# A decoder layer with 64 experts: the second block of the down product in split operands, with its low part made by GpSimd

## The chip, the cores and the metric

The kernel runs on one core of a Trainium2 chip. The metric is the device time of one execution in microseconds (us), as the median of several runs of the same program.

## What is computed

One layer of a decoder for 512 tokens of width 1024. A token mixer (a gated linear recurrence, a state-space model, gates and an output projection) comes first, then a layer norm, then a routed mixture of experts. The change lies in the experts:

```python
for c in range(N_EXPERTS // EXPERT_CHUNK):
    sl = slice(c * EXPERT_CHUNK, (c + 1) * EXPERT_CHUNK)
    g = jnp.einsum('td,edf->tef', xt, w_gate[sl])
    u = jnp.einsum('td,edf->tef', xt, w_up[sl])
    hdn = jax.nn.silu(g) * u * combine[:, sl, None]
    y = y + jnp.einsum('tef,efd->td', hdn, w_down[sl])
```

There are 64 experts with a hidden width of 256; each token goes to 8 of them. For each expert the down product contracts the 256 hidden values, in two blocks of 128, with a weight of 256x1024. Everything is f32.

## The kernel before, in words

**Split operands.** TensorE multiplies f32r operands (a shorter f32) in one pass, and plain f32 slower. Most large products are therefore made of split operands: a value is a high part, its copy rounded to f32r by ScalarE, and a low part, the difference, made by VectorE or GpSimd (POOL). `mm3` (L724) sums three products: high by high, high by low, low by high. In the experts gate_up (L1091) is made so, and the first of the two blocks of the down product (L1118). The second block is one plain f32 product (L1119), of `heT` and the raw weight; the trace shows it as two records.

**The experts.** An expert has a tile of up to 96 rows. Per expert there are three weight loads of 1 MB (gate, up, down; four buffers each), a gather of the rows of x1 from memory, and a scatter that adds the outputs to the accumulator in memory. The engines each run their own program in order and meet by semaphores. The loop is unrolled by four; `u` is the expert within it.

- TensorE (`expert`, L1122): gate_up(e), turning the rows of e+1 (x_turn), down(e-1), turning the hidden values of e (hid_turn). down(e-1) waits for the weight, its low part, the hidden parts and the y copies of the expert before.
- ScalarE (L1404): gate_up_high(e+1) in four parts, silu(e), rows_high(e+1), down_high(e), half of the y copy of e-1, hid_high(e).
- VectorE (L2068): gate_up_low(e+1) in four parts, the hidden product of e, rows_low(e+1), the low part of the first down block of e (L2077), the other half of the y copy of e-1 (L2066), the hidden parts of e (L2082 and L2083).
- POOL (L699): waits until the rows of e are turned, gathers the rows of e+4 (an index copy at L657, then the DMA at L660), then `add_expert(e-1)`: waits for both halves of the y copy, for the landing of the scatter before, scatters (L674) and copies the next index (L667). `yb` has two buffers, the gathered rows four.
- SP (L550): loads gate and up of e+4 once gate_up(e) is done, down of e+4 once down(e) is done.

Operations recorded at L1184 are ScalarE's, at L1473 and L1479 VectorE's, whatever tile they work on: these are lines of helpers. L600 is POOL's subtraction in the first half of the kernel, for weights of the token mixer; L725 to L727 are the three products of `mm3`; L732 are transpositions, among them hid_turn and x_turn.

The lines of `add_expert` and POOL's loop show the order around the change:

```python
with pool.Fori(1, E // 4 - 1) as i:
    for u in range(4):
        pool.wait_ge(S["xT_e_put"], 4 * i + (u + 1))
        gather(4 * i + (4 + u), u, 4 * i + (4 + u))
        add_expert(i, u - 1)
```

Of the kernel before, what the change touches and what calls it, by code (L numbers as in the profile page):

```python
# [26 lines left out]
D = 1024  # L27
# [46 lines left out]
def decoder_layer(nc, A, out):  # L74
# [9 lines left out]
    with ctx:  # L84
# [19 lines left out]
        def at(off, cols, rows_=P):  # L104
            assert off + cols <= COLS, (off, cols)
            return arena[0:rows_, off:off + cols]
# [8 lines left out]
        def part(name, off, n, width):  # L115

            assert off % 8 == 0 and off + n * width <= COLS
            t = nc.alloc_sbuf_tensor_at(name, (P, n * width), f32r, offset=arena_at + 4 * off)
            return t[:, :].rearrange("p (k t) -> p k t", k=n)
# [152 lines left out]
        gu_hi = [part(f"gate_up_high{n}", o, 2, w)[:, :, 0:KD * F].rearrange("p w (k f) -> p w k f", k=KD)  # L272
                 for n, (o, w) in enumerate(((x_off, KD * F), (b1 + 8192, sg_off - b1 - 8192)))]
        gu_lo = [part(f"gate_up_low{n}", o, 2 * KD, F) for n, o in enumerate(gu_at)]
        heT = [at(b1 + 10240 + 512 * n, SL) for n in range(2)]
        heT_hi = [part(f"hidden_high{n}", b1 + 10336 + 512 * n, 1, SL)[:, 0] for n in range(2)]
        heT_lo = [part(f"hidden_low{n}", b1 + 10432 + 512 * n, 1, SL)[:, 0] for n in range(2)]
        dn_hi = [part(f"down_high{n}", o, 1, D)[:, 0] for n, o in enumerate((sg_off + 4 * D, m_off))]
        dn_lo = [part(f"down_low{n}", o, 1, D)[:, 0] for n, o in enumerate(dn_at)]
        hid_e = [at(tail + 5632 + n * F, F, SL) for n in range(2)]  # L280
        ohT = at(b1 + 10240, F).rearrange("p (k s) -> p k s", k=2)
        yb = [at(late + 8192 + n * D, D, SL) for n in range(2)]
# [9 lines left out]
        def te(off, n=E):  # L292
# [36 lines left out]
        s_x = [sem(f"x_tile_loaded{t}") for t in range(TT)]  # L329
        names = """ple_val b_loaded v_split rows_added col_seen sc_col  acc_stored slot_col  U2_turned b_val  rows_loaded s5_loaded bc_loaded wu_high wu_low const_ready xT_put rows_put rows_kept  # L330
            bc_put bc_kept u_put u_kept u_stored dar_ready polar_ready
            powers_ready powers_put powers_kept lru_c_ready
            high_ready low_ready w_high w_split K_kept u2_loaded bd_loaded bd_zeroed U_put U_kept xproj_put conv_begun conv_done
            R_ready RT_put RT_kept gproj_put g_kept Q_ready K_put K_ready k_stored M_loaded S_put h_ready
            gates_put gates_kept decay_ready square_ready ix_ready mult2_ready mult_ready lru_done
# [4 lines left out]
            picks_ready table_put table_kept tokT_put idx_ready ple_put pg_biased pg_sig ple_done  # L340
            sh_put sh_silu sh_hid sh_hT_put sh_hT sh_y_put sh_done texp_ready 
            xT_e_put xT_e_high xT_e_low g_e_put silu_e hid_e hT_e_put hT_e_kept y_e_put y_e_act y_e_dve
             hT_e_high dn_e_high dn_e_low
             gu_e_high gu_e_low
             o_w         o_y_kept o_put o_act o_dve 
            over_done out_ready out_stored""".split()
# [235 lines left out]
        def _(pool):  # L582
# [72 lines left out]
            def gather(e, u, n):  # L655

                nc.gpsimd.tensor_copy(idxcol[:, u:u + 1].bitcast(i32), idxT[:, bass.ds(e, 1)].bitcast(i32)).then_inc(S["slot_col"], 1)  # L657
                pool.wait_ge(S["slot_col"], n + 1)
                pool.sem_inc(S["col_seen"], 1)
                nc.gpsimd.indirect_dma_start(  # L660
                    out=xg[u], out_offset=None, in_=x1_dram,
                    in_offset=bass.IndirectOffsetOnAxis(ap=idxcol[:, u:u + 1].bitcast(u32), axis=0),
                    bounds_check=T - 1, oob_is_err=False).then_inc(s_gath[u], 16)
# [21 lines left out]
            def add_expert(i, u, more=True):  # L685
                pool.wait_ge(S["y_e_act"], 4 * i + u + 1)
                pool.wait_ge(S["y_e_dve"], 4 * i + u + 1)
                add_rows(u % 2, u % 2, 4 * i + u)
                if more:
                    rows_col((u + 1) % 2, 4 * i + (u + 1))  # L690

            for u in range(4):
                pool.wait_ge(S["xT_e_put"], u + 1)
                gather(4 + u, u, 4 + u)
                if u == 1:
                    pool.wait_ge(S["acc_stored"], 16 * TT)
                if u:
                    add_expert(0, u - 1)
            with pool.Fori(1, E // 4 - 1) as i:  # L699
                for u in range(4):  # L700
                    pool.wait_ge(S["xT_e_put"], 4 * i + (u + 1))
                    gather(4 * i + (4 + u), u, 4 * i + (4 + u))
                    add_expert(i, u - 1)
            for u in range(E - 4, E):
                add_expert(0, u - 1)
            add_expert(0, E - 1, more=False)
            n_over = pool.value_load(novi[0:1, 0:1].bitcast(i32), min_val=0, max_val=OV)
            with pool.If(n_over > 0):
# [21 lines left out]
        def _(pe):  # L730
# [106 lines left out]
            for b in range(NB):  # L837
# [14 lines left out]
                    last.then_inc(S["gproj_put"], 1)  # L852

                if b == 0:
                    pe.wait_ge(S["powers_kept"], 1)
                g_proj(0)

                pe.wait_ge(S["U2_turned"], b + 1)
# [251 lines left out]
            def down(i, u):  # L1110
                pe.wait_ge(s_wdn[u % 4], 16 * i + 16 * (u // 4 + 1))
                pe.wait_ge(S["dn_e_low"], 4 * i + u + 1)
                pe.wait_ge(S["hT_e_kept"], 4 * i + u + 1)
                wait(pe, S["y_e_act"], 4 * i + u)
                wait(pe, S["y_e_dve"], 4 * i + u)
                for hf in range(2):
                    hs = slice(hf * 512, (hf + 1) * 512)
                    mm3(banks[5 + hf][0:SL, :], heT_hi[u % 2], heT_lo[u % 2], dn_hi[u % 2][:, hs], dn_lo[u % 4][:, hs], True, False)  # L1118
                    last = mm(banks[5 + hf][0:SL, :], heT[u % 2], dn[u % 4][:, 1, hs], start=False, stop=True)  # L1119
                last.then_inc(S["y_e_put"], 1)  # L1120

            def expert(i, u, more=True):  # L1122
# [59 lines left out]
        def _(act):  # L1182
# [205 lines left out]
            def down_high(i, u):  # L1388
                act.wait_ge(s_wdn[u % 4], 16 * i + 16 * (u // 4 + 1))
                wait(act, S["y_e_put"], 4 * i + u - 1)  # L1390
                if isinstance(i, int) and i == 0 and u == 1:
                    act.wait_ge(S["acc_stored"], 16 * TT)
                f(dn_hi[u % 2], dn[u % 4][:, 0], ACT.Copy).then_inc(S["dn_e_high"], 1)

            def hid_high(i, u):
                act.wait_ge(S["hT_e_put"], 4 * i + u + 1)
                f(heT_hi[u % 2], banks[4][:, 0:SL], ACT.Copy).then_inc(S["hT_e_high"], 1)

            def y_kept(i, u):
                wait(act, S["rows_added"], 64 * i + 16 * (u - 1))  # L1400
# [65 lines left out]
        def _(dve):  # L1466
# [5 lines left out]
            def tt(out_, a, b_, op):  # L1472
                return V_.tensor_tensor(out_, a, b_, op)  # L1473
# [139 lines left out]
            V_.memset(pw[:, 0, 0, :], 1.0)  # L1613
            V_.memset(pw[:, 0, 1, :], 0.0)
            d()
            dve.sem_inc(S["powers_kept"], 1)

            dve.wait_ge(S["bc_kept"], 4)
            zr, zi = bc(misc[:, 0, :], 2, GP), bc(misc[:, 1, :], 2, GP)
# [448 lines left out]
            def expert(i, u, more=True):  # L2068
                if more:
                    gate_up_low(i, u + 1)  # L2070
                dve.wait_ge(S["silu_e"], 4 * i + u + 1)
                stt(hid_e[u % 2], hid_e[u % 2], gateT[:, bass.ds(4 * i + u, 1)],
                    banks[2 + u % 2][0:SL, F:2 * F], ALU.mult, ALU.mult).then_inc(S["hid_e"], 1)
                if more:
                    rows_low(i, u + 1)
                dve.wait_ge(S["dn_e_high"], 4 * i + u + 1)
                tt(dn_lo[u % 4], dn[u % 4][:, 0], dn_hi[u % 2].bitcast(f32), ALU.subtract).then_inc(S["dn_e_low"], 1)  # L2077
                if not isinstance(i, int) or u >= 1:
                    y_kept(i, u - 1)
                wait(dve, S["y_e_put"], 4 * i + u - 1)  # L2080
                dve.wait_ge(S["hT_e_high"], 4 * i + u + 1)
                V_.tensor_copy(heT[u % 2], banks[4][:, SL:2 * SL])  # L2082
                tt(heT_lo[u % 2], banks[4][:, 0:SL], heT_hi[u % 2].bitcast(f32), ALU.subtract).then_inc(S["hT_e_kept"], 1)  # L2083

            sh_hid(0)
            sh_hid(1)
# [75 lines left out]
```

## Time and profile before

| what | value |
|---|---|
| runs | 1419.01, 1420.51 and 1417.1 us; median 1419.01 |
| span of the profiled execution | 1416.3 us, 19603 instructions |
| TensorE busy | 1365.2 us (96%) |
| VectorE busy | 973.6 us (69%) |
| ScalarE busy | 702.7 us (50%) |
| POOL busy | 466.9 us (33%) |
| mean granted clock of TensorE | 0.987 |
| DMA, mean over the span | 223 GB/s |

The span runs from the first to the last instruction of the one profiled execution; the page gives no other time for that execution, so its span is what the prediction is summed against, and the runs lie within 0.8 to 4.2 us of it. A busy share is a mean over the whole span, in which the experts are the second half, from about 745 us on. An engine counts as busy while its records last, and TensorE's records overlap, as their ends are modelled. Behind the sign <- a row names what ended the idle time in front of an instruction.

### The profile page before, as it was taken

How to read it: one execution, taken by the hardware profiler on the slowest of the kernel's cores; microseconds unless marked ns; L12 is line 12 of the kernel's file. 1: busy time of each engine (PE TensorE's matmuls, PEld its weight loads, DVE VectorE, ACT ScalarE, POOL GpSimd, SP SyncE). 2: the span in 40 equal slices, each digit the busy share in tenths (PEclk: the TensorE clock that was granted, in tenths of full speed). 3: DMA queues.
4: the chain of work that ended last, by engine and by line, in shares of the span. 5: the costliest groups of instructions: out<-in, count | busy, mean ns of one | idle time of the engine just before them, and what ended most of it. 6: DMA issues, size and time to landing. Idle time of an engine off the chain costs nothing.

```text
span 1416.3 us, 19603 instructions
## 1 busy us (share of the span) xinstructions
PE 1365.2 (96%) x6615; PEld 979.4 (69%) x6615; DVE 973.6 (69%) x1437; ACT 702.7 (50%) x1006; POOL 466.9 (33%) x359
## 2 busy tenths in 40 slices
PE   7999999999999999999999999999999999999991
PEld 6777877767788888874646666666666666666660
DVE  6989898977211112649537888887877787887874
ACT  5246474658122223110024666676766666676652
POOL 0004142325344453000001333434344565554430
PEclk9999999999999999999999999999999999999996
DMA  9044454343223335650068999999999999999974
GB/s 261 16 126 78 89 100 80 85 68 97 82 84 98 103 97 183 247 208 1 5 232 327 353 365 359 370 360 372 360 373 365 372 372 373 367 368 373 367 248 137
DMA packets 140919, 315.82 MB, mean 223 GB/s; under 512 B 18129, under 2 KB 99713, under 8 KB 115457
## 3 DMA queue, kind: packets, MB, share of 16 engines
q1 hardware_dynamic: 126528, 281.50, 56.9%
q0 software_dynamic: 14336, 33.59, 9.9%
q8 instruction: 35, 0.57, 0.2%
q14 instruction: 20, 0.16, 0.0%
HBM read 297.27 MB, written 34.54 MB: 234 GB/s over the span
## 4 chain that ended last, share of the span: by engine, by line
PE 71%; DMA 12%; DVE 8%; issue 3%; ACT 2%; DVEq 2%; POOL 1%; SPq 1%; ACTq 0%; POOLq 0%
PE bank L725 17%; PE bank L727 16%; PE bank L726 16%; DMA gate_up<-moe_w_up_in 11%; PE bank L1119 5%; PE bank L732 5%; PE bank L906 3%; DVE arena L1473 3%; PE bank L984 2%; DVEq L1470 2%; DVE arena L1479 1%; PE bank L1004 1%; ACT gate_up_high L1184 1%; PE bank L1078 1%; ACT arena L1184 1%
## 5 line engine op out<-in xcount | busy, mean ns | idle before, releaser
L1473 DVE TENSOR_TENSOR gate_up_low<-gate_up,gate_up_high 128x1024 fp32r<-128x1024 f32 x256 | 296.4, 1220 | 95.0 <-ACT gate_up_high L1184 95.0
L1184 ACT ACTIVATE gate_up_high<-gate_up 128x1024 fp32r<-128x1024 f32 x256 | 249.7, 1049 | 91.2 <-DMA gate_up<-moe_w_up_in 91.1
L1184 ACT ACTIVATE arena<-bank 96x512 f32<-96x512 f32 (+5 forms) x244 | 128.8, 554 | 235.4 <-PE bank L727 113.2
L674 POOL DMA_INDIRECT acc_dram<-arena x64 | 116.5, 1821 | 303.0 <-DMA acc_dram<-arena 271.0
L725 PE MATMUL bank<-gate_up_high,rows_high 128*96 128x512 f32 x512 | 206.1, 403 | 4.4 <-DVE rows_low L1473 3.9
L1473 DVE TENSOR_TENSOR arena<-arena 128x512 f32<-128x512 f32 (+11 forms) x300 | 195.7, 687 | 15.9 <-ACT arena L1184 3.2
L727 PE MATMUL bank<-gate_up_high,rows_low 128*96 128x512 f32 x512 | 202.6, 396 | 0.0
L726 PE MATMUL bank<-gate_up_low,rows_high 128*96 128x512 f32 x512 | 200.9, 392 | 0.0
L732 PEld LDWEIGHTS bank<-arena 96*128 96x128 f32 (+5 forms) x1001 | 127.0, 186 | 57.4 <-issue 39.1
L600 POOL TENSOR_TENSOR wb_low<-arena,wb_high 128x1024 fp32r<-128x1024 f32 (+1 forms) x38 | 100.1, 2637 | 152.4 <-ACT wb_high L1184 152.4
L732 PE MATMUL bank<-arena 96*128 96x96 f32 (+5 forms) x1001 | 127.9, 265 | 10.3 <-DMA arena<-x_in 7.1
L657 POOL COPY arena<-arena 96x1 int32 (+1 forms) x64 | 89.0, 1391 | 128.0 <-DVEq L1470 81.4
L1119 PE MATMUL bank<-down,arena 128*96 128x512 f32 x256 | 130.6, 592 | 0.0
L1184 ACT ACTIVATE wb_high<-arena 128x1024 fp32r<-128x1024 f32 (+1 forms) x40 | 45.8, 1145 | 149.9 <-DMA arena<-w_glu_in 84.0
L1184 ACT ACTIVATE arena<-arena 128x512 f32<-128x512 f32 (+5 forms) x66 | 43.7, 692 | 143.1 <-DVE arena L1473 80.5
L725 PEld LDWEIGHTS bank<-gate_up_high,rows_high 128*96 128x96 f32 x512 | 83.8, 164 | 38.7 <-DVE rows_low L1473 5.7
L1479 DVE SCALAR_TENSOR_TENSOR arena<-bank,arena 128x511 f32<-128x511 f32 (+3 forms) x44 | 32.3, 747 | 111.4 <-PE bank L727 109.1
L727 PEld LDWEIGHTS bank<-gate_up_high,rows_low 128*96 128x96 f32 x512 | 82.5, 161 | 36.1
L660 POOL DMA_INDIRECT arena<-x_dram,arena x64 | 87.4, 1366 | 56.0 <-POOL arena L657 36.8
L726 PEld LDWEIGHTS bank<-gate_up_low,rows_high 128*96 128x96 f32 x512 | 82.9, 162 | 32.3 <-issue 0.3
L1473 DVE TENSOR_TENSOR down_low<-down,down_high 128x1024 fp32r<-128x1024 f32 x64 | 77.8, 1215 | 5.7 <-ACT down_high L1184 5.3
L725 PE MATMUL bank<-down_high,hidden_high 128*96 128x512 f32 x128 | 79.8, 623 | 1.4 <-DVE hidden_low L1473 1.4
(173 smaller groups left out, 2589.2 us busy)
## 6 DMA issues: line engine op xcount, KB each, us to landing
gate_up<-moe_w_gate_in SPq DMA_DIRECT2D x64, 1024.0 KB
gate_up<-moe_w_up_in SPq DMA_DIRECT2D x64, 1024.0 KB
down<-moe_w_down_in SPq DMA_DIRECT2D x64, 1024.0 KB
arena<-w_in_in SPq DMA_DIRECT2D x40, 512.0 KB, 4.1
arena<-w_glu_in SPq DMA_DIRECT2D x16, 512.0 KB, 3.9
arena<-w_lru_out_in SPq DMA_DIRECT2D x8, 768.0 KB, 4.8
arena<-x_in SPq DMA_DIRECT2D x8, 512.0 KB, 5.3
wu<-w_in_in SPq DMA_DIRECT2D x8, 512.0 KB, 7.8
```

Of the source, the lines that this page charges most:

```text
L600: nc.gpsimd.tensor_tensor(lo, w, hi.bitcast(f32), ALU.subtract).then_inc(S["w_split"], 1)
L657: nc.gpsimd.tensor_copy(idxcol[:, u:u + 1].bitcast(i32), idxT[:, bass.ds(e, 1)].bitcast(i32)).then_inc(S["slot_col"], 1)
L660: nc.gpsimd.indirect_dma_start(out=xg[u], out_offset=None, in_=x1_dram, in_offset=bass.IndirectOffsetOnAxis(ap=idxcol[:, u:u + 1].bitcast( ...
L674: nc.gpsimd.indirect_dma_start(out=acc_dram, out_offset=bass.IndirectOffsetOnAxis(ap=idxcol[:, 4 + c:5 + c].bitcast(u32), axis=0), in_=yb[ ...
L725: mm(dst, w_hi, v_hi, start=start, stop=False)
L726: mm(dst, w_hi, v_lo, start=False, stop=False)
L727: return mm(dst, w_lo, v_hi, start=False, stop=stop)
L732: return nc.tensor.transpose(dst, src, ident[0:n, 0:n])
L1119: last = mm(banks[5 + hf][0:SL, :], heT[u % 2], dn[u % 4][:, 1, hs], start=False, stop=True)
L1184: return nc.scalar.activation(out_, in_, func, **kw)
L1473: return V_.tensor_tensor(out_, a, b_, op)
L1479: return V_.scalar_tensor_tensor(out_, a, s, b_, op0, op1)
```

## The change

- The second block of the down product is made of split operands too: `down` calls `mm3` for both blocks, twelve products in place of six split and two plain ones.
- ScalarE makes the high parts of both weight blocks, in two instructions per expert, and the high part of both hidden blocks in one. VectorE makes the low part of the first weight block as before, and the low part of both hidden blocks in one instruction; its plain copy of the second hidden block goes.
- POOL makes the low part of the second weight block (`down_low2`), in place in the weight's buffer. In its program this stands behind the gather and ahead of `add_expert`. TensorE's `down` waits for it.
- The high part of the second block lies, for even experts, in the space of the accumulator, so ScalarE waits for the stored accumulator one expert earlier.
- The semaphore `powers_kept` goes; its waiter waits for a second count of `powers_ready`, which VectorE raises at the same place.

```diff
@@ -272,11 +272,11 @@
         gu_hi = [part(f"gate_up_high{n}", o, 2, w)[:, :, 0:KD * F].rearrange("p w (k f) -> p w k f", k=KD)
                  for n, (o, w) in enumerate(((x_off, KD * F), (b1 + 8192, sg_off - b1 - 8192)))]
         gu_lo = [part(f"gate_up_low{n}", o, 2 * KD, F) for n, o in enumerate(gu_at)]
-        heT = [at(b1 + 10240 + 512 * n, SL) for n in range(2)]
-        heT_hi = [part(f"hidden_high{n}", b1 + 10336 + 512 * n, 1, SL)[:, 0] for n in range(2)]
-        heT_lo = [part(f"hidden_low{n}", b1 + 10432 + 512 * n, 1, SL)[:, 0] for n in range(2)]
-        dn_hi = [part(f"down_high{n}", o, 1, D)[:, 0] for n, o in enumerate((sg_off + 4 * D, m_off))]
-        dn_lo = [part(f"down_low{n}", o, 1, D)[:, 0] for n, o in enumerate(dn_at)]
+        heT_hi = [part(f"hidden_high{n}", b1 + 10240 + 512 * n, 2, SL) for n in range(2)]
+        heT_lo = [part(f"hidden_low{n}", b1 + 10432 + 512 * n, 2, SL) for n in range(2)]
+        dn_hi = [[part(f"down_high{n}{k}", o, 1, D)[:, 0] for k, o in enumerate(os)]
+                 for n, os in enumerate(((sg_off + 4 * D, m_off + D), (m_off, m_off + 2 * D)))]
+        dn_lo = [part(f"down_low{n}", o, 2, D) for n, o in enumerate(dn_at)]
         hid_e = [at(tail + 5632 + n * F, F, SL) for n in range(2)]
         ohT = at(b1 + 10240, F).rearrange("p (k s) -> p k s", k=2)
         yb = [at(late + 8192 + n * D, D, SL) for n in range(2)]
@@ -329,7 +329,7 @@
         s_x = [sem(f"x_tile_loaded{t}") for t in range(TT)]
         names = """ple_val b_loaded v_split rows_added col_seen sc_col  acc_stored slot_col  U2_turned b_val  rows_loaded s5_loaded bc_loaded wu_high wu_low const_ready xT_put rows_put rows_kept
             bc_put bc_kept u_put u_kept u_stored dar_ready polar_ready
-            powers_ready powers_put powers_kept lru_c_ready
+            powers_ready powers_put lru_c_ready
             high_ready low_ready w_high w_split K_kept u2_loaded bd_loaded bd_zeroed U_put U_kept xproj_put conv_begun conv_done
             R_ready RT_put RT_kept gproj_put g_kept Q_ready K_put K_ready k_stored M_loaded S_put h_ready
             gates_put gates_kept decay_ready square_ready ix_ready mult2_ready mult_ready lru_done
@@ -340,7 +340,7 @@
             picks_ready table_put table_kept tokT_put idx_ready ple_put pg_biased pg_sig ple_done
             sh_put sh_silu sh_hid sh_hT_put sh_hT sh_y_put sh_done texp_ready 
             xT_e_put xT_e_high xT_e_low g_e_put silu_e hid_e hT_e_put hT_e_kept y_e_put y_e_act y_e_dve
-             hT_e_high dn_e_high dn_e_low
+             hT_e_high dn_e_high dn_e_low dn_e_low2
              gu_e_high gu_e_low
              o_w         o_y_kept o_put o_act o_dve 
             over_done out_ready out_stored""".split()
@@ -689,20 +689,30 @@
                 if more:
                     rows_col((u + 1) % 2, 4 * i + (u + 1))
 
+            def down_low2(i, u):
+
+                pool.wait_ge(S["dn_e_high"], 8 * i + 2 * (u + 1))
+                nc.gpsimd.tensor_tensor(dn_lo[u % 4][:, 1], dn[u % 4][:, 1], dn_hi[u % 2][1].bitcast(f32),
+                                        ALU.subtract).then_inc(S["dn_e_low2"], 1)
+
             for u in range(4):
                 pool.wait_ge(S["xT_e_put"], u + 1)
                 gather(4 + u, u, 4 + u)
                 if u == 1:
                     pool.wait_ge(S["acc_stored"], 16 * TT)
                 if u:
+                    down_low2(0, u - 1)
                     add_expert(0, u - 1)
             with pool.Fori(1, E // 4 - 1) as i:
                 for u in range(4):
                     pool.wait_ge(S["xT_e_put"], 4 * i + (u + 1))
                     gather(4 * i + (4 + u), u, 4 * i + (4 + u))
+                    down_low2(i, u - 1)
                     add_expert(i, u - 1)
             for u in range(E - 4, E):
+                down_low2(0, u - 1)
                 add_expert(0, u - 1)
+            down_low2(0, E - 1)
             add_expert(0, E - 1, more=False)
             n_over = pool.value_load(novi[0:1, 0:1].bitcast(i32), min_val=0, max_val=OV)
             with pool.If(n_over > 0):
@@ -852,7 +862,7 @@
                     last.then_inc(S["gproj_put"], 1)
 
                 if b == 0:
-                    pe.wait_ge(S["powers_kept"], 1)
+                    pe.wait_ge(S["powers_ready"], 2)
                 g_proj(0)
 
                 pe.wait_ge(S["U2_turned"], b + 1)
@@ -1110,13 +1120,15 @@
             def down(i, u):
                 pe.wait_ge(s_wdn[u % 4], 16 * i + 16 * (u // 4 + 1))
                 pe.wait_ge(S["dn_e_low"], 4 * i + u + 1)
+                pe.wait_ge(S["dn_e_low2"], 4 * i + u + 1)
                 pe.wait_ge(S["hT_e_kept"], 4 * i + u + 1)
                 wait(pe, S["y_e_act"], 4 * i + u)
                 wait(pe, S["y_e_dve"], 4 * i + u)
                 for hf in range(2):
                     hs = slice(hf * 512, (hf + 1) * 512)
-                    mm3(banks[5 + hf][0:SL, :], heT_hi[u % 2], heT_lo[u % 2], dn_hi[u % 2][:, hs], dn_lo[u % 4][:, hs], True, False)
-                    last = mm(banks[5 + hf][0:SL, :], heT[u % 2], dn[u % 4][:, 1, hs], start=False, stop=True)
+                    for k in range(2):
+                        last = mm3(banks[5 + hf][0:SL, :], heT_hi[u % 2][:, k], heT_lo[u % 2][:, k], dn_hi[u % 2][k][:, hs],
+                                   dn_lo[u % 4][:, k, hs], k == 0, k == 1)
                 last.then_inc(S["y_e_put"], 1)
 
             def expert(i, u, more=True):
@@ -1388,13 +1400,14 @@
             def down_high(i, u):
                 act.wait_ge(s_wdn[u % 4], 16 * i + 16 * (u // 4 + 1))
                 wait(act, S["y_e_put"], 4 * i + u - 1)
-                if isinstance(i, int) and i == 0 and u == 1:
+                if isinstance(i, int) and i == 0 and u == 0:
                     act.wait_ge(S["acc_stored"], 16 * TT)
-                f(dn_hi[u % 2], dn[u % 4][:, 0], ACT.Copy).then_inc(S["dn_e_high"], 1)
+                for k in range(2):
+                    f(dn_hi[u % 2][k], dn[u % 4][:, k], ACT.Copy).then_inc(S["dn_e_high"], 1)
 
             def hid_high(i, u):
                 act.wait_ge(S["hT_e_put"], 4 * i + u + 1)
-                f(heT_hi[u % 2], banks[4][:, 0:SL], ACT.Copy).then_inc(S["hT_e_high"], 1)
+                f(heT_hi[u % 2], banks[4][:, 0:2 * SL].rearrange("p (k x) -> p k x", k=2), ACT.Copy).then_inc(S["hT_e_high"], 1)
 
             def y_kept(i, u):
                 wait(act, S["rows_added"], 64 * i + 16 * (u - 1))
@@ -1613,7 +1626,7 @@
             V_.memset(pw[:, 0, 0, :], 1.0)
             V_.memset(pw[:, 0, 1, :], 0.0)
             d()
-            dve.sem_inc(S["powers_kept"], 1)
+            dve.sem_inc(S["powers_ready"], 1)
 
             dve.wait_ge(S["bc_kept"], 4)
             zr, zi = bc(misc[:, 0, :], 2, GP), bc(misc[:, 1, :], 2, GP)
@@ -2073,14 +2086,14 @@
                     banks[2 + u % 2][0:SL, F:2 * F], ALU.mult, ALU.mult).then_inc(S["hid_e"], 1)
                 if more:
                     rows_low(i, u + 1)
-                dve.wait_ge(S["dn_e_high"], 4 * i + u + 1)
-                tt(dn_lo[u % 4], dn[u % 4][:, 0], dn_hi[u % 2].bitcast(f32), ALU.subtract).then_inc(S["dn_e_low"], 1)
+                dve.wait_ge(S["dn_e_high"], 8 * i + 2 * u + 1)
+                tt(dn_lo[u % 4][:, 0], dn[u % 4][:, 0], dn_hi[u % 2][0].bitcast(f32), ALU.subtract).then_inc(S["dn_e_low"], 1)
                 if not isinstance(i, int) or u >= 1:
                     y_kept(i, u - 1)
                 wait(dve, S["y_e_put"], 4 * i + u - 1)
                 dve.wait_ge(S["hT_e_high"], 4 * i + u + 1)
-                V_.tensor_copy(heT[u % 2], banks[4][:, SL:2 * SL])
-                tt(heT_lo[u % 2], banks[4][:, 0:SL], heT_hi[u % 2].bitcast(f32), ALU.subtract).then_inc(S["hT_e_kept"], 1)
+                tt(heT_lo[u % 2], banks[4][:, 0:2 * SL].rearrange("p (k x) -> p k x", k=2), heT_hi[u % 2].bitcast(f32),
+                   ALU.subtract).then_inc(S["hT_e_kept"], 1)
 
             sh_hid(0)
             sh_hid(1)
```

## Rows read from the trace of the kernel before

**Rows 1.** Window in the loop: length, PE, PEld, DVE, ACT, POOL busy; clock; DMA; GB/s.
```profile
1150.00:1200.00 50.00, 50.00 (x226) 33.91 (x225) 40.51 (x58) 33.18 (x50) 29.64 (x20) 1.00 1.02 373
```

**Rows 2.** Waits from 700 to 1380 us: in total, times, longest.
```profile
ACT gate_up_high L1184 <- DMA gate_up<-moe_w_up_in: 91.1, 49, 3.3
...
ACT arena L1184 <- PE bank L1119: 74.8, 61, 1.4
...
POOL acc_dram L674 <- DMA acc_dram<-arena: 267.4, 58, 7.6
```

**Rows 3.** Timeline of one late expert: start, length in us, engine, line, operation.
```profile
964.67 0.45 PE L725 MATMUL bank<-down_high,hidden_high 128*96 128x512 f32 x1
...
966.97 1.02 PE L1119 MATMUL bank<-down,arena 128*96 128x512 f32 x2
...
967.83 0.37 PE L732 MATMUL bank<-arena 96*128 96x96 f32 x2
...
970.44 1.00 POOL L660 DMA_INDIRECT arena<-x_dram,arena  x1 [0.88 <-DVE arena L2066]
...
976.17 2.08 POOL L674 DMA_INDIRECT acc_dram<-arena  x1 [4.73 <-DMA acc_dram<-arena]
```

**Rows 4.** Timeline of the first two experts.
```profile
772.97 0.37 PE L732 MATMUL bank<-arena 96*128 96x96 f32 x2
...
773.17 0.69 DVE L2066 COPY arena<-bank 96x512 f32<-96x512 f32 x1
...
774.86 1.50 POOL L674 DMA_INDIRECT acc_dram<-arena  x1 [11.09 <-issue]
...
774.89 4.63 DVE L1473 TENSOR_TENSOR gate_up_low<-gate_up,gate_up_high 128x1024 fp32r<-128x1024 f32 x4 [0.53 <-ACT gate_up_high L1184]
...
776.11 2.31 POOL L657 COPY arena<-arena 96x1 int32<-96x1 int32 x1
...
779.30 1.10 POOL L660 DMA_INDIRECT arena<-x_dram,arena  x1 [0.89 <-POOL arena L657]
...
782.72 0.36 PE L732 MATMUL bank<-arena 96*128 96x96 f32 x2
...
784.88 2.30 POOL L674 DMA_INDIRECT acc_dram<-arena  x1 [4.48 <-issue]
...
790.15 1.00 POOL L660 DMA_INDIRECT arena<-x_dram,arena  x1 [0.86 <-POOL arena L657]
```

**Rows 5.** By line and shape: count | busy, mean ns | idle before.
```profile
L600 POOL TENSOR_TENSOR wb_low<-arena,wb_high 128x1024 fp32r<-128x1024 f32 x31 | 75.6, 2442 | 121.9 <-ACT wb_high L1184 121.9
...
L600 POOL TENSOR_TENSOR wa_low<-arena,wa_high 128x1024 fp32r<-128x1024 f32 x12 | 30.1, 2522 | 126.5 <-ACT wa_high L1184 126.5
...
L1184 ACT ACTIVATE down_high<-down 128x1024 fp32r<-128x1024 f32 x63 | 66.7, 1058 | 0.0
```

**Rows 6.** Timeline of POOL ahead of the loop, one index copy.
```profile
744.50 0.18 POOL L657 COPY arena<-arena 96x1 int32<-96x1 int32 x1 [31.39 <-PE bank L732]
```

**Rows 7.** Timeline of POOL, the shortest and the longest of 58 rounds.
```profile
877.25 1.44 POOL L674 DMA_INDIRECT acc_dram<-arena  x1 [5.86 <-DMA acc_dram<-arena]
...
879.90 1.23 POOL L660 DMA_INDIRECT arena<-x_dram,arena  x1 [0.89 <-POOL arena L657]
...
1231.79 2.28 POOL L674 DMA_INDIRECT acc_dram<-arena  x1 [3.83 <-DMA acc_dram<-arena]
...
1237.07 2.42 POOL L660 DMA_INDIRECT arena<-x_dram,arena  x1 [0.89 <-POOL arena L657]
```

**Rows 8.** Timeline, from the end of the last round with a gather to the last scatter.
```profile
1346.01 0.36 PE L732 MATMUL bank<-arena 96*128 96x96 f32 x2
...
1391.04 1.42 POOL L674 DMA_INDIRECT acc_dram<-arena  x1 [3.54 <-DMA acc_dram<-arena]
```

**Rows 9.** DMA issues: KB where known, median us from issue to landing.
```profile
acc_dram<-arena POOLq DMA_INDIRECT x64, 9.0
```

**Rows 10.** Windows near the end, columns as in rows 1.
```profile
1386.00:1393.00 7.00, 3.13 (x10) 1.32 (x9) 0.69 (x1) 1.88 (x2) 2.92 (x3) 1.00 0.23 32
```

## The prediction, made before the result was known

> **What bounds the kernel now.** I read the busy shares first, then the windows of the loop over the 64 experts, then the waits in it, then the timeline of single experts. In the window [rows 1] TensorE is busy for all of 50.00 us, but so are the DMA engines: a share of 1.02, at 373 GB/s. The waits say which of the two leads: ScalarE stands before gate_up_high 49 times, 91.1 us in all, because weights have not landed [rows 2]. The loads are issued four experts ahead, so a transfer that is late at such a distance means a full pipe. From the end of the first expert's down product at 772.97 to the end of the 59th at 1346.01 [rows 4, 8] there are 58 rounds in 573.04 us: **9.88 us per expert**, set by the DMA stream, with TensorE only just keeping up.
>
> The reader should also see where POOL stands. It has no bearing on TensorE now, and it runs late: 267.4 us of waits for the landing of the scatter before [rows 2]. In [rows 3] a down product ends at 967.83, but its rows are scattered at 976.17, after a gather at 970.44. That lateness costs nothing today, because only buffers of gathered rows and of outputs hang on POOL, two and four experts deep.
>
> **The change, part by part.** *TensorE.* For each half the plain f32 product (the two records of L1119) becomes three products of split parts. In [rows 3] the plain one lasts from 966.97 to the next work on TensorE at 967.83, 0.86 us. From 964.67 to 966.97 lie six split products and one plain one, so a split product takes (2.30 - 0.86) / 6 = 0.24 us. Down was 3.16 us and becomes 12 x 0.24 = 2.88: 0.28 less per expert, 18 us over 64, if TensorE set the pace.
>
> *ScalarE* gets a second down_high, 1.06 us [rows 5], and a hidden_high of twice the width. The cover is its present wait before the y copy, 74.8 us over 61 experts, 1.2 us each [rows 2]; without that cover it would cost 64 us. *VectorE* loses the copy of the plain half and doubles hidden_low: nothing either way, behind its wait for ScalarE. That down_high of expert 0 rather than 1 waits for the stored accumulator is a start-up matter: I take 1 us, 0 to 3. The semaphore that is replaced by a second count of powers_ready costs nothing: the same engine raises it at the same place.
>
> *POOL* gets one subtraction of 128x1024 per expert. Alike ones at L600 take 2.44 and 2.52 us [rows 5]; I take 2.5. As work that is 160 us over 64 experts, or 12.5 in a window of 50 where POOL has 20 to spare [rows 1], and looks free. **It is the place that matters.** POOL's order is now: scatter(e-2), index copies, gather(e+4), subtraction(e-1), scatter(e-1). TensorE's down(e-1) waits for subtraction(e-1). Scatter(e-2) waits for the y copies of down(e-2). So each down product now waits for POOL to go through scatter, copies, gather and subtraction after the previous down product: a ring through three engines, once per expert. What is queued behind the waiting down product on TensorE is the transposition of the hidden rows and the next gate_up, so they all wait too, and behind g_e_put and y_e_put wait SP's loads.
>
> The ring, step by step, from the first two experts, where POOL is not yet late and the ring can be read directly [rows 4]:
> - End of down to start of scatter: 772.97 to 774.86, 1.89 us, and 782.72 to 784.88, 2.16 us (the y copy begins at 773.17 and takes 0.69; the rest is POOL's own start). Mean 2.02.
> - Start of scatter to end of gather: 774.86 to 780.40, 5.54 us, and 784.88 to 791.15, 6.27 us. Mean 5.90. Over the 58 rounds it runs from 3.88 to 7.70 [rows 7]. I stay with the first two rounds, because there scatter follows its y copy at once and gate_up_low begins with it, as it will in the ring.
> - Subtraction: 2.5 us. The next POOL record can begin before the one before it ends: the index copy of 776.11 starts 0.25 us before the scatter's record ends, behind another copy. I take off 0.4, as the ends of such records are not exact; nothing to 0.5.
> - Hand-over to TensorE: not shown for this pair; the nearest is TensorE to VectorE, 772.97 to 773.17, 0.2 us. Bounds 0 and 0.4.
> - Down: 2.88 us.
>
> Sum: 2.02 + 5.90 + 2.5 - 0.4 + 0.2 + 2.88 = 13.1; I take **13.0 us** per round, 3.12 over the present 9.88, and over 58 rounds 181 us. The shortest the rows allow is 1.89 + 3.88 + 2.44 - 0.5 + 0 + 2.88 = 10.6 us. The longest is 2.16 + 7.70 + 2.52 + 0.4 + 2.88 and one VectorE instruction to wait for, 4.63 / 4 = 1.16 us [rows 4], together 16.8. Both exceed 9.88. The landing of the scatter before, 9.0 us in the median [rows 9], has time within 13. The DMA stream has slack then, and TensorE stands about 3 us in each round.
>
> *The end.* The last five experts have no gather. From 1346.01 to the last scatter at 1391.04 there are now 45.03 us [rows 8]. In the ring a round without gather costs 2.02 + about 2.4 for scatter and index copy (1.25 to 3.56, by the start and end of the copy at 776.11, less the scatter's start) + 2.5 + 0.2 + 2.88 = 10.0. Five of them and the way to the last scatter give 50 + 2 = 52, 7 us more.
>
> Total: 181 + 7 + 1 = 189 us on a span of 1416.3, 1605. The median of the runs shown is 2.7 us above that span, so **1608 us**.
>
> What POOL's subtraction does to VectorE stands apart. An index copy of 96x1 takes 0.18 us ahead of the loop [rows 6] and 2.31 beside gate_up_low [rows 4], and it ends where one of the four subtractions in that row ends: 774.89 + 3 x 1.16 = 778.4. So POOL can be held until a VectorE instruction is over. The Trainium skill (GPSIMD Engine Reference, Key points) says the two engines share their SBUF interfaces, with contention where a VectorE instruction has two SBUF inputs, as gate_up_low has. By that rule alone the subtraction could meet it as well, and the ring would be the longer one of the rival below.
>
> **The rivals.** *Hidden after all (not slower).* POOL's idle time takes the work, and the DMA stream still sets 9.88 us. For it: the DMA share of 1.02, and POOL's waits. It holds only if the ring closes in 9.88; the shortest sum of the rows is 10.6, so some step would have to be much faster than any row shows. Time: 1419, same. *TensorE set the pace and is relieved.* 18 us less, 1401. For it: 50.00 of 50 us busy; against: the waits for weights, and the ring stands in the way all the same. *Short ring*: rounds of 10.6 to 11.5 us, as in POOL's quick rounds, 1 to 5 us at the end: 1461 to 1518. *Contended ring*: subtraction and copies meet VectorE every time, 14.4 to 16.8 us a round, with the end 10 to 20 us longer; at 15.2 it is 309 + 17 us, 1745. For it: 7.70 as a row that exists. Against: at the time of the subtraction VectorE is through with gate_up_low, which ends 4.6 us after the scatter starts [rows 4]. I add nothing for TensorE's clock: in a window where it is busy for 3.13 of 7 us the granted clock is still 1.00 [rows 10].
>
> **How the numbers follow.** Forecast (ring of 11.5 to 14.4 us, 1520 to 1690): 0.80. Contended ring: 0.09. Short ring: 0.06. Same: 0.03. Faster: 0.02. The range 1520 to 1690 is the forecast's own, from the spread of scatter to gather, and leaves out 2 in 10. Slower by over 0.2% (2.8 us, about what a measurement of this kernel can tell from no change): 0.95.
>
> **What would show it.** Right: TensorE's wait before L725's down product is put down to POOL's subtraction, some 3 us per expert; the waits of ScalarE for weights and of POOL for the scatter before are nearly gone; DMA share in the loop falls to about 0.78; down takes 2.9 us. Each step has its row: scatter to gather near 5.9, subtraction near 2.5. Wrong: a DMA share still near 1, rounds below 10 us, or a subtraction that begins before the scatter of the expert before.

## The result and the profile after

The changed kernel takes 1735.82 us against 1419.51 for the kernel before: a ratio of 1.2238, 95% interval 1.2223 to 1.2253. Slower was forecast, but 1735.82 lies above the range of 1520 to 1690. The span is 1733.9 us, 317.6 more.

First the busy shares of the changed kernel (engine, us, share of the span, instructions), then a window in its loop with the columns of [rows 1].

```profile
PE 1470.3 (85%) x6743; PEld 1072.8 (62%) x6743; DVE 1071.7 (62%) x1373; ACT 771.0 (44%) x1070; POOL 641.4 (37%) x423
```

```profile
1000.00:1200.00 200.00, 153.55 (x617) 108.83 (x616) 129.46 (x135) 104.47 (x149) 97.83 (x68) 0.85 0.69 245
```

No engine is the bound any more. TensorE is busy for 153.55 of 200 us, POOL for less than half, and the DMA share is 0.69 where it was 1.02. A loop in which everybody waits asks for the waits. These are three of the longest of the changed kernel from 700 to 1690 us, as in [rows 2].

```profile
POOL acc_dram L674 <- issue: 388.9, 56, 7.8
...
DVE arena L2079 <- PE bank L737: 238.6, 59, 4.7
...
PE bank L735 <- issue: 209.3, 59, 4.4
```

The waits of [rows 2] for the scatter before are not among the long ones, and ScalarE's for weights are down to 0.3 us, as the page's group of costliest instructions shows (count, busy us, mean ns, idle time before):

```profile
L1196 ACT ACTIVATE gate_up_high<-gate_up 128x1024 fp32r<-128x1024 f32 x256 | 249.4, 1052 | 0.3 <-DMA gate_up<-moe_w_up_in 0.3
```

In their place TensorE stands 59 times ahead of the first down product, VectorE stands 59 times for the end of down, and POOL 56 times ahead of its scatter. The label "issue" hides whom TensorE and POOL wait for; it takes the timeline of one expert to see it.

```profile
1047.92 2.30 POOL L657 COPY arena<-arena 96x1 int32 x1
...
1051.11 1.10 POOL L660 DMA_INDIRECT arena<-x_dram,arena  x1 [0.89 <-POOL arena L657]
...
1052.23 2.37 POOL L695 TENSOR_TENSOR down_low<-down,down_high 128x1024 fp32r<-128x1024 f32 x1
...
1053.33 2.37 DVE L1486 TENSOR_TENSOR down_low<-down,down_high 128x1024 fp32r<-128x1024 f32 x1 [0.31 <-ACT down_high L1196]
...
1054.81 0.71 PE L735 MATMUL bank<-down_high,hidden_high 128*96 128x512 f32 x1 [3.37 <-issue]
...
1055.32 0.63 PE L736 MATMUL bank<-down_low,hidden_high 128*96 128x512 f32 x1
...
1055.75 0.63 PE L737 MATMUL bank<-down_high,hidden_low 128*96 128x512 f32 x1
...
1058.58 0.40 PE L736 MATMUL bank<-down_low,hidden_high 128*96 128x512 f32 x1
...
1058.82 0.40 PE L737 MATMUL bank<-down_high,hidden_low 128*96 128x512 f32 x1
...
1059.33 0.69 DVE L2079 COPY arena<-bank 96x512 f32<-96x512 f32 x1 [3.63 <-PE bank L737]
...
1061.20 2.46 POOL L674 DMA_INDIRECT acc_dram<-arena  x1 [6.60 <-issue]
```

Read it down the page. POOL gathers, and the subtraction begins 0.02 us after the gather's end. It ends at 1054.60; TensorE begins down at 1054.81. VectorE copies the output, and POOL scatters at 1061.20 to begin the next round. This is the ring. The second thing to see is the distance between the products: 0.43 us from 1055.32 to 1055.75, and 0.24 from 1058.58 to 1058.82. The granted clock (the column behind POOL's) in short windows of the same stretch says why.

```profile
1051.60:1054.00 2.40, 0.00 (x0) 0.00 (x0) 1.81 (x4) 2.40 (x4) 2.38 (x2) 1.00 1.05 329
1054.80:1056.80 2.00, 1.99 (x5) 1.40 (x6) 0.90 (x1) 0.00 (x0) 0.00 (x0) 0.50 0.64 250
1056.80:1059.00 2.20, 2.20 (x8) 1.46 (x8) 0.00 (x0) 0.00 (x0) 0.00 (x0) 0.75 0.00 0
```

TensorE stands idle in the first window, still at a granted 1.00 (2.4 GHz); when it starts again the grant is 0.50 (1.2 GHz), and it comes back while down runs. The Trainium skill (TensorE: Matmul & The Clock Gate, Part 1: The HAM clock gate) says that an idle array falls to half its clock and that activity brings it back; the 0.43 and 0.24 us of these rows agree with a factor near two.

Over the 58 rounds with a gather, from the end of one down to the end of the next, the steps are these (worked out from the timeline's records, in us; forecast from the prediction):

```
step                             forecast  mean   shortest  longest
end of down to start of scatter    2.02    2.06    1.76     3.21
scatter to end of gather           5.90    5.78    5.43     6.44
records that overlap / gap        -0.40    0.02    0.01     0.03
subtraction                        2.50    2.37    2.36     2.38
hand-over to TensorE               0.20    0.18    0.09     0.24
down                               2.88    4.68    4.22     5.21
round                             13.0    15.09   14.34    16.43
```

The rounds run from 774.15 to 1649.46 us, 875.31 us, where they took 573.04: 302.3 us more. The way from there to the last scatter is 59.1 us against 45.0, 14.0 more, and the first round begins 1.2 us later: 317.5, the whole difference.

### The profile page after: what moved, and what is told of

Read it like the earlier page. It is cut to its first block, busy times and chain, and to the rows that moved or that the text cites. A ratio compares the mean times of both kernels' runs of the same rounds, so it can differ in the third digit from the quotient of the medians.

```text
span 1733.9 us, 20044 instructions
## 1 busy us (share of the span) xinstructions
PE 1470.3 (85%) x6743; PEld 1072.8 (62%) x6743; DVE 1071.7 (62%) x1373; ACT 771.0 (44%) x1070; POOL 641.4 (37%) x423
## 4 chain that ended last, share of the span: by engine, by line
PE 76%; issue 13%; DVE 6%; DVEq 2%; ACT 1%; DMA 1%; POOL 1%; ACTq 0%; SPq 0%; POOLq 0%
PE bank L735 21%; PE bank L737 20%; PE bank L736 20%; PE bank L742 5%; PE bank L916 3%; DVE arena L1486 2%; PE bank L994 2%; DVEq L1483 2%; PE bank L1014 1%; DVE arena L1492 1%; PE bank L1088 1%; DVE lru_low L1486 1%; PE bank L930 1%; PE bank L924 1%; PE bank L1006 1%
## 5 line engine op out<-in xcount | busy, mean ns | idle before, releaser
L735 PE MATMUL bank<-down_high,hidden_high 128*96 128x512 f32 x256 | 153.1, 598 | 215.7 <-issue 210.1
L1486 DVE TENSOR_TENSOR gate_up_low<-gate_up,gate_up_high 128x1024 fp32r<-128x1024 f32 x256 | 302.9, 1245 | 32.7 <-ACT gate_up_high L1196 32.7
L735 PEld LDWEIGHTS bank<-down_high,hidden_high 128*96 128x96 f32 x256 | 62.3, 243 | 249.3 <-issue 225.1
L2079 DVE COPY arena<-bank 96x512 f32<-96x512 f32 x64 | 43.9, 686 | 249.5 <-PE bank L737 249.5
L657 POOL COPY arena<-arena 96x1 int32 (+1 forms) x64 | 134.6, 2103 | 128.0 <-DVEq L1483 81.4
L1486 DVE TENSOR_TENSOR down_low<-down,down_high 128x1024 fp32r<-128x1024 f32 x64 | 157.8, 2466 | 19.0 <-ACT down_high L1196 19.0
L695 POOL TENSOR_TENSOR down_low<-down,down_high 128x1024 fp32r<-128x1024 f32 x64 | 153.5, 2399 | 2.1 <-ACT down_high L1196 0.9
L736 PE MATMUL bank<-down_low,hidden_high 128*96 128x512 f32 x256 | 143.8, 562 | 0.0
L737 PE MATMUL bank<-down_high,hidden_low 128*96 128x512 f32 x256 | 142.6, 557 | 0.0
L1196 ACT ACTIVATE down_high<-down 128x1024 fp32r<-128x1024 f32 x128 | 128.2, 1058 | 0.0
```

The costliest lines, as they stand in the source:

```text
L695: nc.gpsimd.tensor_tensor(dn_lo[u % 4][:, 1], dn[u % 4][:, 1], dn_hi[u % 2][1].bitcast(f32), ALU.subtract).then_inc(S["dn_e_low2"], 1)
L735: mm(dst, w_hi, v_hi, start=start, stop=False)
L736: mm(dst, w_hi, v_lo, start=False, stop=False)
L737: return mm(dst, w_lo, v_hi, start=False, stop=stop)
L1196: return nc.scalar.activation(out_, in_, func, **kw)
L2079: V_.tensor_copy(yb[u % 2][:, 512:1024], banks[6][0:SL, :]).then_inc(S["y_e_dve"], 1)
```

## The experiments

Four theories were set against each other. *Ring*: the order on POOL closes a round through three engines, and its whole length is paid. *Clock*, on top of it: down is long because the clock falls in TensorE's wait. The rivals: *contention*, that subtractions on POOL and VectorE hold each other up wherever they stand, and *slow split products*, that twelve split products take 4.7 us for reasons of their own. All ratios are to the kernel before, run on the same chip. Of each edit the lines in the loop are shown; the turns unrolled ahead of it and behind it change alike.

**The low part one expert ahead (e1).** POOL subtracts for e, and not for e-1, ahead of the scatter of e-1.

```diff
                     gather(4 * i + (4 + u), u, 4 * i + (4 + u))
-                    down_low2(i, u - 1)
+                    down_low2(i, u)
                     add_expert(i, u - 1)
```

> POOL makes the low part of expert e, not of e-1, between the gather and the scatter of e-1; nothing else differs from the changed kernel. Ring theory (the place of the subtraction closes a ring of 15.1 us through POOL, TensorE and the y copies once per expert): now the ring spans two experts, so it asks for only about 7.5 us per expert and the DMA stream sets the pace again: 9.9 to 10.5 us per expert, 1415 to 1455 us. Contention theory (POOL's subtraction and VectorE's exclude each other, wherever they stand): VectorE's 8.3 us per expert become about 10.7 with 2.4 of standing still, so 1470 to 1500 us. Theory of slow split products (down is 4.7 us long because of its operands, not of a clock): TensorE needs 11.5 us per expert, 1510 us.

1440.99 us, ratio 1.0167 (1.0137 to 1.0197), 10.16 us per round. The same instructions in nearly the same place, one expert earlier, give back 295 of the 316 us. Ring holds; slow split products (1510 us) falls, and so does contention in the size it forecast (1470 and more). Some 22 us over the kernel before are left, and the profiled execution, with 1432.91 us the fastest of the four, shows where to look. VectorE's group of gate_up_low from 780 to 1350 us takes 1481 ns in place of 1220. And the time is not lost evenly: 52 of the 58 rounds take 9.63 us in the mean, six take 12.7 to 16.1. In each of the six POOL's gather or its subtraction lasts 5.2 to 7.7 us beside VectorE, TensorE waits 2.2 to 3.3 us ahead of down, and in five of them down runs in part at the lower clock. The group, and one of the six rounds from the timeline:

```profile
L1485 DVE TENSOR_TENSOR gate_up_low<-gate_up,gate_up_high 128x1024 fp32r<-128x1024 f32 x225 | 320.2, 1481 | 21.1 <-ACT gate_up_high L1195 21.0
```

```profile
976.75 7.72 POOL L660 DMA_INDIRECT arena<-x_dram,arena  x1 [0.87 <-POOL arena L657]
...
978.98 4.61 DVE L1485 TENSOR_TENSOR gate_up_low<-gate_up,gate_up_high 128x1024 fp32r<-128x1024 f32 x4
...
987.07 0.64 PE L734 MATMUL bank<-down_high,hidden_high 128*96 128x512 f32 x1 [3.29 <-issue]
```

**The second low part on VectorE (e2).** `down_low2` goes from POOL; VectorE does the same subtraction behind its own.

```diff
+                dve.wait_ge(S["dn_e_high"], 8 * i + 2 * u + 2)
+                tt(dn_lo[u % 4][:, 1], dn[u % 4][:, 1], dn_hi[u % 2][1].bitcast(f32), ALU.subtract).then_inc(S["dn_e_low2"], 1)
```

> VectorE makes the second low part too, behind the first; POOL has gather and scatter alone, as in the kernel before. All twelve products stay. Ring theory: no ring, VectorE 9.6 us per expert, hidden behind the DMA stream at 9.9: 1415 to 1450 us. Contention theory: the same, as no engine but VectorE subtracts. Theory of slow split products: 1510 us.

1418.70 us, ratio 0.9997 (0.9987 to 1.0007). The split products cost nothing and bring nothing: the loop moves at the pace of the DMA stream, 9.87 us per round against 9.88. ScalarE's second down_high and its earlier wait for the accumulator are in this kernel too, so they cost nothing either. A window of this kernel, columns as in [rows 1]; the DMA share is 1.02 as before:

```profile
1000.00:1200.00 200.00, 193.99 (x927) 140.30 (x926) 182.95 (x223) 155.15 (x224) 94.30 (x83) 1.00 1.02 369
```

**TensorE kept busy in its wait (e3).** Four plain products of constants ahead of down.

```diff
             def down(i, u):
+                for _ in range(4):
+                    mm(banks[7][0:SL, :], ident[:, 0:SL], lnp[:, 2, 0:512], start=True, stop=True)
```

> Ahead of the wait for the low part, TensorE multiplies constants into an unused bank four times (plain f32, 0.86 us each), which fills its wait of 3.4 to 4.3 us; the output does not change. Clock theory (down takes 4.7 us because the granted clock fell while TensorE waited): down takes 2.9 us, a round 13.3 us, 1736 - 58 x 1.8 = 1630 us (1615 to 1655). Theory of slow split products: down stays at 4.7 us, 1736 us or a little more.

1633.49 us, ratio 1.1506 (1.1483 to 1.1529). More work, 102 us less than the changed kernel. Down takes 2.83 us (2.81 to 2.85 over all rounds), a round 13.23, and all other steps are within 0.02 of the table above. A window of this kernel, columns as in [rows 1]:

```profile
1000.00:1200.00 200.00, 196.63 (x819) 123.61 (x818) 146.30 (x151) 116.41 (x166) 109.58 (x75) 1.00 0.78 276
```

The clock is 1.00 throughout, and the DMA share is the 0.78 that the prediction named for rounds of 13 us. Clock holds, and this is its size.

**The subtraction ahead of the gather (e4).**

```diff
+                    down_low2(i, u - 1)
                     pool.wait_ge(S["xT_e_put"], 4 * i + (u + 1))
                     gather(4 * i + (4 + u), u, 4 * i + (4 + u))
-                    down_low2(i, u - 1)
                     add_expert(i, u - 1)
```

> POOL subtracts ahead of the gather, behind the scatter and its index copy. Ring theory: the ring loses the second copy and the gather, 2.4 to 3.4 of the 5.8 us, so a round takes about 12 us, 1540 to 1600 us, less if TensorE's clock recovers with the shorter wait. Contention theory: as many subtractions beside as many, 1700 us or more.

1621.10 us, ratio 1.1418 (1.1393 to 1.1444): in the right direction, but less than expected. The timeline of this kernel, two rounds in a row:

```profile
1105.65 1.45 POOL L674 DMA_INDIRECT acc_dram<-arena  x1 [4.47 <-issue]
1105.69 7.34 DVE L1487 TENSOR_TENSOR gate_up_low<-gate_up,gate_up_high 128x1024 fp32r<-128x1024 f32 x4 [0.52 <-ACT gate_up_high L1197]
...
1106.92 2.74 POOL L695 TENSOR_TENSOR down_low<-down,down_high 128x1024 fp32r<-128x1024 f32 x1
...
1117.14 5.07 POOL L674 DMA_INDIRECT acc_dram<-arena  x1 [4.36 <-issue]
...
1121.89 2.83 POOL L695 TENSOR_TENSOR down_low<-down,down_high 128x1024 fp32r<-128x1024 f32 x1
```

In the first round the ring is short, but the subtraction stands beside VectorE's four, which take 7.34 us in place of 4.63 [rows 4]. VectorE is then late, and its next four stand beside the scatter, which takes 5.07 us in place of 1.45. So it goes on in pairs: one round takes 9.97 us in the mean, the next 16.16, and in that one TensorE waits 3.8 us ahead of down, which then takes 4.87 us, most of it at the lower clock. The saving of one round is spent in the other. Neither theory alone gave this number: the ring is there, the two engines hold each other up where they meet, and the price of the clock is paid in every second round.

**A spare subtraction in the kernel before (e5).** POOL subtracts constants into unused space between gather and scatter; nobody waits.

```diff
                     gather(4 * i + (4 + u), u, 4 * i + (4 + u))
+                    spare(u)
                     add_expert(i, u - 1)
```

> The kernel before, with one more subtraction of 128x1024 per expert on POOL between gather and scatter, of constants into unused space; nobody waits for it. Ring theory: without a waiter there is no ring, the subtraction goes into POOL's wait for the scatter before, 1417 to 1435 us. Contention theory (each subtraction on POOL takes its 2.4 us from VectorE's): VectorE's 8.1 us per expert become 10.5, past the DMA stream's 9.9, so 1450 to 1480 us or more.

1435.51 us, ratio 1.0117 (1.0102 to 1.0132), just past the upper end of what the ring theory said. So without a waiter a subtraction costs 17 us and not 316, but it is not free. About half of it lies behind the 58 rounds, on the way to the last scatter (53.8 us, 45.0 in the kernel before).

**The spare subtraction in the changed kernel (e6)**, ahead of the one that down waits for.

```diff
                     gather(4 * i + (4 + u), u, 4 * i + (4 + u))
+                    spare()
                     down_low2(i, u - 1)
```

> The changed kernel with that spare subtraction too, ahead of the one that down waits for. Ring theory: every microsecond in the ring counts in full, so 63 x 2.4 = 150 us more, 1880 to 1900 us, and somewhat above where the longer wait lowers the clock for longer (up to 5.2 us for every down: 1930). Contention theory: VectorE stands idle for a third of a round of 15 us, a second subtraction finds room, under 1780 us.

1869.76 us, ratio 1.3176 (1.3150 to 1.3201): 134 us more for 64 subtractions, a little under the expected 144 to 164. A round is 17.16 us, 2.07 more; down stays at 4.65, and scatter to gather is 0.18 shorter. POOL's part of one round, from the timeline:

```profile
1107.64 1.45 POOL L674 DMA_INDIRECT acc_dram<-arena  x1 [6.87 <-issue]
...
1112.06 1.13 POOL L660 DMA_INDIRECT arena<-x_dram,arena  x1 [0.87 <-POOL arena L657]
...
1113.21 2.37 POOL L704 TENSOR_TENSOR arena<-arena 128x1024 f32<-128x1024 f32 x1
...
1115.52 2.34 POOL L695 TENSOR_TENSOR down_low<-down,down_high 128x1024 fp32r<-128x1024 f32 x1
```

What stands in the ring is paid nearly in full, and the contention theory's 1780 is out.

**A narrow subtraction (e7).** POOL subtracts 64 of the 1024 columns; the product that would read the low part of the second block reads that of the first.

```diff
-                nc.gpsimd.tensor_tensor(dn_lo[u % 4][:, 1], dn[u % 4][:, 1], dn_hi[u % 2][1].bitcast(f32),
+                nc.gpsimd.tensor_tensor(dn_lo[u % 4][:, 1, 0:64], dn[u % 4][:, 1, 0:64], dn_hi[u % 2][1][:, 0:64].bitcast(f32),
```

> POOL subtracts 64 of 1024 columns; the second block's middle product takes the low part of the first block in place of its own. Ring theory: 2.2 us less in the ring, so at most 1736 - 58 x 2.2 - 5 x 2.2 = 1597 us, and down to 1500 where the shorter wait (1 to 2 us) leaves the clock up and down takes 2.9 us. Contention theory: nothing left to contend, 1420 to 1440 us.

1516.87 us, ratio 1.0689 (1.0665 to 1.0712). The subtraction takes 0.34 us and a round 11.52. The timeline of one round, from the scatter to the next down:

```profile
1104.64 1.45 POOL L674 DMA_INDIRECT acc_dram<-arena  x1 [5.06 <-issue]
...
1109.06 1.13 POOL L660 DMA_INDIRECT arena<-x_dram,arena  x1 [0.86 <-POOL arena L657]
...
1110.21 0.34 POOL L695 TENSOR_TENSOR down_low<-down,down_high 128x64 fp32r<-128x64 f32 x1
...
1110.76 0.45 PE L735 MATMUL bank<-down_high,hidden_high 128*96 128x512 f32 x1 [1.34 <-issue]
```

TensorE's wait is here 1.34 us. With only 0.34 us of subtraction left the kernel is still 98 us behind the one before: the wait for POOL's place costs that much even when POOL has next to nothing to do there. In 46 of the 58 rounds down is back at 2.8 us; in the other 12, behind waits of 2.2 to 2.4 us, it takes 3.95 to 5.20.

**Filling in place of subtracting (e8).** The kernel before, with POOL writing 2900 constants per partition where e5 subtracted; this asks what e5's 17 us are. (`powers_kept` goes as in the change, to make room for a semaphore that counts the fills.)

```diff
+                nc.gpsimd.memset(filled, 0.0).then_inc(S["spare_done"], 1)
```

> The kernel before with POOL filling 2900 columns of unused space (some 2.5 us, one output and no input) where e5 had its spare subtraction (2.56 us, two inputs, 1435.5 us). If e5's 17 us came from POOL and VectorE sharing their way to memory for subtractions, they go: 1416 to 1424 us, and VectorE's gate_up_low is back at 1.22 us from 1.38. If they came from POOL being held up, so that scatters and y copies are late, they stay: 1430 to 1440 us.

1418.90 us, ratio 0.9999 (0.9989 to 1.0009). The groups by line and shape from 780 to 1350 us, first of e5, then of this kernel:

```profile
L1486 DVE TENSOR_TENSOR gate_up_low<-gate_up,gate_up_high 128x1024 fp32r<-128x1024 f32 x227 | 298.7, 1376 | 17.4 <-ACT gate_up_high L1197 17.4
L1486 DVE TENSOR_TENSOR down_low<-down,down_high 128x1024 fp32r<-128x1024 f32 x57 | 94.6, 1659 | 4.6 <-ACT down_high L1197 4.6
...
L698 POOL TENSOR_TENSOR arena<-arena 128x1024 f32<-128x1024 f32 x56 | 143.2, 2558 | 1.2
```

```profile
L1485 DVE TENSOR_TENSOR gate_up_low<-gate_up,gate_up_high 128x1024 fp32r<-128x1024 f32 x229 | 265.2, 1220 | 87.7 <-ACT gate_up_high L1196 87.7
L1485 DVE TENSOR_TENSOR down_low<-down,down_high 128x1024 fp32r<-128x1024 f32 x58 | 70.5, 1215 | 4.9 <-ACT down_high L1196 4.9
...
L697 POOL MEMSET arena<- 128x2900 f32 x57 | 145.5, 2553 | 0.0
```

POOL is taken for the same time in both, 2.55 us. Only beside the subtraction do VectorE's two-input instructions grow, from 1220 to 1376 and from 1215 to 1659 ns, and only there is time lost. The 17 us are contention of subtractions and not POOL's time as such, and in a small size the contention theory is right. By which way they are paid is not shown: in e5 POOL is held up as well, and its scatters begin 10.6 us after the end of down in the mean, against 6.6 here and 6.4 in the kernel before.

## Why the prediction was wrong, point by point

- *The bound before*, the DMA stream at 9.88 us per expert with TensorE just keeping up: shown by e2, where the cheaper down product (0.28 us less was forecast) brings the shortest rounds from 9.73 to 9.41 us and leaves the mean where it was.
- *The ring*: right in its place and in most of its steps. That its order is the cause is shown by e1, that its length is paid by e6 and e7. Its scatter-to-gather step was 5.78 us against 5.90, the subtraction 2.37 against 2.50, the hand-over 0.18 against 0.20.
- **The step that failed** is "I add nothing for TensorE's clock". It rested on one window in which TensorE was busy for 3.13 of 7 us at 1.00 [rows 10]. That window was cut too short: TensorE's last product in it ends at 1389.13, the window at 1393.00, and in the stretch behind it the granted clock of the same trace is 0.50. Nor was that the only place to read it: behind two waits of 1.82 and 1.80 us in the token mixer the products of the kernel before lie 0.43 us apart, at 0.50 (the rows stand below this list). Down takes 4.68 us and not 2.88: 1.80 x 58 = 104 us. In e3, with the wait filled, the kernel takes 1633 us, inside the range. Clock (104), overlap (24), the end (7) and the 0.1 us a round by which the sum was rounded down (6), less 13 for the other steps, make up the 128 us between 1608 and 1736.
- *The overlap of records* was taken off as 0.4 us; the subtraction begins 0.02 us after the gather's record ends. 0.42 x 58 = 24 us. The row it was drawn from was of an index copy behind a scatter.
- *The contended ring*, the rival whose time came nearest (1745), was near by its number, and that was luck. It wanted scatter to gather and the subtraction longer than the forecast took them; they were 5.78 and 2.37 us, a little shorter, and the rounds grew mostly by the clock. Contention is in the ring all the same, inside the 5.90 that the prediction drew from two contended rounds: the index copy of L657 takes 2.30 us in every one of the 58 rounds, and 0.18 ahead of the loop [rows 6]. Against the shortest round before, 3.88 us [rows 7], this is an estimated 1.9 us a round, 110 us in all; no run took it out by itself. Beside the subtraction it falls on VectorE's down_low (2.47 us in the mean, 1.22 before), which nobody waits for there.
- *The end*: 14.0 us and not 7; of the last five downs two stand behind waits of 3.80 and 5.55 us and take 5.10 and 5.11 us, at the lower clock.
- *How the profile would show it*: the waits for weights and for the scatter before went, as forecast. The DMA share was forecast at 0.78 and is 0.69, as the rounds are longer. TensorE's wait was to be put down to POOL's subtraction; the profile files nearly all of it under "issue".
- Open: the remaining 22 us of e1 were not tried by themselves. That they are contention is argued from its trace, six rounds in which POOL is held beside VectorE and gate_up_low at 1.48 us; how much of the ring's own length is contention was not measured either.

The rows on the clock, all of the kernel before: three products of the token mixer, then windows with the columns of [rows 1].

```profile
357.25 0.79 PE L725 MATMUL bank<-lru_high,wb_high 128*128 128x512 f32 x1 [1.80 <-DVE lru_low L1473]
357.84 0.63 PE L726 MATMUL bank<-lru_low,wb_high 128*128 128x512 f32 x1
358.27 0.63 PE L727 MATMUL bank<-lru_high,wb_low 128*128 128x512 f32 x1
```

```profile
355.95:362.75 6.80, 5.50 (x13) 4.33 (x14) 4.32 (x6) 0.00 (x0) 0.70 (x1) 0.50 0.00 0
1389.20:1393.00 3.80, 0.00 (x0) 0.00 (x0) 0.69 (x1) 1.88 (x2) 1.42 (x1) 1.00 0.05 8
1393.60:1400.00 6.40, 0.00 (x0) 0.00 (x0) 0.44 (x1) 0.00 (x0) 0.00 (x0) 0.50 0.63 184
```

## What to carry to other kernels

Before a piece of work goes to an engine with time to spare, write down what stands ahead of it in that engine's order and whom that waits for: if the chain comes back to the instruction that will wait for the new work, its whole length is a floor for the loop, however idle the engine is. Moving the work one turn ahead, so that the ring spans two turns, costs nothing to write and gave back 295 of 316 us here. And a forecast of a new regular wait on TensorE has to price what comes after the wait at the lower clock as well.

## What the runs showed of the hardware that was not expected

- Behind waits of 3.0 to 4.4 us the granted clock stood at 0.50 for at least 3.0 us of down in each of the 58 rounds of the changed kernel (down never took less than 4.22 us); filling the wait with useless products made the kernel 102 us faster. In e7 the 42 downs behind waits of 0.97 to 1.37 us took 2.81 to 2.85 us.
- POOL's and VectorE's two-input subtractions slow each other: four of VectorE take 7.34 us and not 4.63 beside one of POOL (e4). A fill of the same length on POOL leaves VectorE at 1220 and 1215 ns (e8). The Trainium skill (GPSIMD Engine Reference, Key points) names VectorE instructions with two SBUF inputs among those that contend with GpSimd; the runs with subtractions agree, and beside the fill, which has no input, VectorE lost nothing.
- A scatter's descriptors on POOL took 1.45 us, and 5.07 beside VectorE's subtractions (e4); a gather's took 1.0 us, and 7.72 while VectorE worked without a gap (e1).
